# Attention scores of both KV groups in one step: one step for four matmuls, alternating between the upper and the lower rows of the TensorE array

## The chip, the cores and the metric

The kernel runs on the eight NeuronCores of one Trainium2 chip, all with the same program. The cores exchange nothing. Core c computes 2048 tokens (a quarter of one of the two sequences). The metric is the device time in microseconds (us) of the slowest core.

## The reference

A decoder block over x (2, 8192, 1024) with two gated branches. The change touches branch B only, the sliding-window attention. It has 8 query heads of 64 columns in 2 KV groups of 4 heads, a window of 128 keys, and blocks of 128 queries that each see their own key block and the one before.

```python
h = rms_norm(x, norm_gain)
pool_u, pool_z, q, k, v, attn_z, gate_logits = split(h @ w_in)
pool_branch = (pool_mix(pool_u) * pool_scale * silu(pool_z)) @ w_branch_pool
q, k = rope(q), rope(k)                                   # 8 query heads, 2 KV heads, 64 wide
s = einsum('bnqkgd,bnskd->bnkgqs', q_blocks, k_blocks_and_previous) * 64**-0.5
s = where(0 <= qpos - kpos < 128, s, -1e30)
p = softmax(concatenate([s, sink]))[..., :-1]
o = einsum('bnkgqs,bnskd->bnqkgd', p, v_blocks_and_previous)
attn_branch = (o * silu(attn_z)) @ w_branch_attn
merged = sigmoid(gate0) * pool_branch + sigmoid(gate1) * attn_branch
out = rms_norm(x + merged @ w_out, final_gain)
```

## The kernel before

A core works through its 2048 tokens in NS = 4 **blocks** s of 512 tokens, each of four **tiles** t of 128. All five engines walk the same list `order` of steps (kind, s, i). Each takes its own part of a step, in the order of the list, and waits on semaphores for what it needs. The list is made by weaving short lists of stages (`weave` takes one stage of each list in turn):

- `stages_a1`, `stages_a2`: norm and transpose (`tr`), values (`v`), projections of k and q with rotary positions (`rope`, `rot`)
- `stages_b`, the attention and the pooling mixer. `sc` is the scores: two matmuls of a [64 x 128] slice of kT with a [64 x 512] slice of qT for one KV group g. KV group 0 lies in partitions 0 to 63, group 1 in 64 to 127. After each pair ScalarE exponentiates 128 x 1024 scores into PT[g] and VectorE multiplies them by the mask. `pv` is probabilities times values. `fin` (VectorE) divides by the denominator and gates, into `go`. `got` transposes `go` on TensorE. `z`, `pz`, `pu`, `pw` are projections (8 matmuls of 512 columns; `pw` 1), `pf` the end of the pooling on VectorE; GpSimd adds the pooling windows between `pu` and `pf`
- `stages_m`: `g0`, `g1` (gates, 8 matmuls each) and `br` (4 + 4 matmuls of the branches). VectorE forms two products m0 and m1 (lines 768, 772), GpSimd adds them to mT (line 853)
- `stages_o`: `o` (output projection, 8 matmuls for half a tile), `res` (residual on VectorE, then a square on ScalarE), `epi` (final norm on VectorE, then the store). SyncE loads the rows of x for the residual of tile t + 2 into the buffer of tile t once that tile's store has landed.

The attention of block s + 1 is woven with the gates of block s; for s + 1 = 3 also with the output projection of block 2, two of its stages to one of attention.

PSUM is handed out by two rings. `one` has four slots of one bank. `two` has two slots of two banks, for `sc`, for the output of a tile's `pv` ("oa") and for the output of a tile's `o` ("y"). A `take` waits until the slot's last user is done: for "sc" its exponential, for "oa" the end of `fin`, for "y" the residual.

Of the kernel before, what the change touches and what calls it, by code (L numbers as in the profile page):

```python
# [127 lines left out]
def schedule():  # L128

    a1 = stages_a1(1)  # L130
    head = weave(stages_a1(0) + stages_a2(0))
    cut = head.index(("rot", 0, 1)) + 1
    out = [("sq", 0, -1), ("cp", 0, -1), ("tr", 0, -1)] + head[:cut] + a1[0] + head[cut:]
    b = stages_b(0)
    out += weave(b[:16], a1[1:])
    out += weave(b[16:], stages_a2(1))
    for s in range(NS - 1):
        if s + 2 < NS:
            a1 = stages_a1(s + 2)
            m = stages_m(s)  # L140
            m[6:6] = [a1[0]]
            out += weave(stages_b(s + 1), m)
            out += weave(a1[1:] + stages_a2(s + 2), stages_o(s))
        else:
            mo = stages_m(s) + stages_o(s)
            pairs = [sum(mo[i:i + 2], []) for i in range(0, len(mo), 2)]
            out += weave(stages_b(s + 1), pairs)
    return out + weave(stages_m(NS - 1)) + weave(stages_o(NS - 1))
# [96 lines left out]
def build_program():  # L245
# [25 lines left out]
    with es:  # L271
# [82 lines left out]
        def pe_program(e):  # L354
# [7 lines left out]
            for kind, s, i in order:  # L362
# [86 lines left out]
                                      start=(kc == 0), stop=(kc == 7))  # L449
                    mm.then_inc(S.zp, 1)  # L450
                elif kind == "sc":
                    n, g = 8 * s + i, i % 2
                    gt = tile_no(s, i // 2)
                    b, old = two.take(("sc", n), S.ex, n + 1)
                    if old:
                        e.wait_ge(*old)
                    e.wait_ge(S.rope, rope_no(s, 4) + 1)
                    t0 = (i // 2) * 128
                    for kb in range(2):
                        sl = (gt - 1 + kb) % 9  # L460
                        mm = e.matmul(bank(b + kb).rearrange("p (j q) -> p j q", j=4),  # L461
                                      lhsT=kT[64 * g:64 * g + 64, sl * 128:(sl + 1) * 128],
                                      rhs=qT[64 * g:64 * g + 64, :, t0:t0 + 128], start=True, stop=True)
                    mm.then_inc(S.scp, 1)
                elif kind == "pv":
                    n, g = 8 * s + i, i % 2
                    gt = tile_no(s, i // 2)
                    if g == 0:
                        oa, old = two.take(("oa", n // 2), S.go, n // 2 + 1)
                        if old:  # L470
                            e.wait_ge(*old)
                    else:
                        oa = two.at["oa", n // 2]
                    e.wait_ge(S.v, gt + 1)
                    e.wait_ge(S.pt, n + 1)
                    for j in range(4):
                        o0 = (oa + g) * 512 + j * 65
                        for kb in range(2):
                            mm = e.matmul(ps[:, o0:o0 + 65], lhsT=PT[n % 2][:, kb, j, :], rhs=vA[:, (gt - 1 + kb) % 9, g, :],  # L479
                                          start=(kb == 0), stop=(kb == 1))  # L480
                    mm.then_inc(S.pvp, 1)
                elif kind == "got":
                    n = 4 * s + i
                    b, old = one.take(("got", n), S.goT, n + 1)
                    if old:
                        e.wait_ge(*old)
                    e.wait_ge(S.go, n + 1)
                    for c in range(4):
                        mm = e.transpose(out=bank_bf(b)[:, c * 128:(c + 1) * 128], in_=go[n % 2][:, c * 128:(c + 1) * 128],
                                         identity=idb[:, :])  # L490
                    mm.then_inc(S.gotp, 1)
                elif kind == "g0":
                    m = 8 * s + i
                    b, old = one.take(("g0", m), S.g0, m + 1)
                    if old:
                        e.wait_ge(*old)
                    if m == 0:
                        e.wait_ge(S.l_ug0, 16)
                    chunk(b, C_G0 + i * 128, h, W, S.g0p)
                elif kind == "g1":  # L500
                    m = 8 * s + i
                    b, old = one.take(("g1", m), S.g1, m + 1)
                    if old:
                        e.wait_ge(*old)
                    if m == 0:
                        e.wait_ge(S.l_ug1, 16)
                    chunk(b, C_G1 + i * 128, h, W, S.g1p)
                elif kind == "br":
                    m = 8 * s + i
                    b, old = one.take(("bp", m), S.m0, m + 1)  # L510
                    if old:
                        e.wait_ge(*old)
                    if m == 0:
                        e.wait_ge(S.l_bp, 16)
                        e.wait_ge(S.l_ba, 16)
                    e.wait_ge(S.gp, 4 * s + 4)
                    for kc in range(4):
                        mm = e.matmul(bank(b), lhsT=w_bp[:, kc, i * 128:(i + 1) * 128], rhs=gpT[s % 2][:, kc, :],  # L518
                                      start=(kc == 0), stop=(kc == 3))
                    mm.then_inc(S.bpp, 1)  # L520
                    b, old = one.take(("ba", m), S.m1, m + 1)
                    if old:
                        e.wait_ge(*old)
                    e.wait_ge(S.goT, 4 * s + 4)
                    for kc in range(4):
                        mm = e.matmul(bank(b), lhsT=w_ba[:, kc, i * 128:(i + 1) * 128], rhs=goT[s % 2][:, kc, :],  # L526
                                      start=(kc == 0), stop=(kc == 3))
                    mm.then_inc(S.bap, 1)
                elif kind == "o":
                    p, half, t = 8 * s + i, i % 2, i // 2  # L530
                    if half == 0:
                        yb, old = two.take(("y", p // 2), S.res, p // 2 + 1)
                        if old:
                            e.wait_ge(*old)
                    else:
                        yb = two.at["y", p // 2]
                    if p == 0:
                        e.wait_ge(S.l_wo, 16)
                    e.wait_ge(S.mT, 8 * s + 8)
                    for kc in range(8):  # L540
                        mm = e.matmul(bank(yb + half), lhsT=mT[:, kc, t * 128:(t + 1) * 128],  # L541
                                      rhs=w_out[:, kc, half * 512:(half + 1) * 512], start=(kc == 0), stop=(kc == 7))
                    mm.then_inc(S.op, 1)
# [3 lines left out]
        def act_program(e):  # L547
            e.wait_ge(S.l_cst, 16)
            e.activation(out=esink[:, :], in_=cst[:, CS_SINK:CS_SINK + 8], func=AF.Exp).then_inc(S.esink, 1)
            for kind, s, i in order:  # L550
# [51 lines left out]
                        e.wait_ge(S.go, n)  # L602
                    e.activation(out=sz[:, :], in_=bank(one.at["z", n]), func=AF.Tanh, scale=0.5).then_inc(S.tz, 1)
                elif kind == "sc":
                    n = 8 * s + i
                    b = two.at["sc", n]
                    e.wait_ge(S.scp, n + 1)
                    if n >= 2:
                        e.wait_ge(S.pvp, n - 1)
                    e.activation(out=PT[n % 2][:, :, :, :].rearrange("p a j q -> p (a j q)"),  # L610
                                 in_=ps[:, b * 512:(b + 2) * 512], func=AF.Exp, scale=0.125).then_inc(S.ex, 1)
                elif kind == "got":
                    n = 4 * s + i
                    e.wait_ge(S.gotp, n + 1)
# [28 lines left out]
        def dve_program(e):  # L643
# [8 lines left out]
            for kind, s, i in order:  # L652
# [80 lines left out]
                    e.scalar_tensor_tensor(out=sz[:, :], in0=sz[:, :], scalar=1.0, in1=bank(one.at["z", n]), op0=ALU.add,  # L733
                                           op1=ALU.mult).then_inc(S.sz, 1)
                elif kind == "sc":
                    n = 8 * s + i
                    m0 = 256 if n < 2 else 0
                    mp = msk[:, m0:m0 + 256].rearrange("p (a q) -> p a q", a=2).unsqueeze(2).to_broadcast([128, 2, 4, 128])
                    e.wait_ge(S.ex, n + 1)
                    e.tensor_tensor(out=PT[n % 2][:, :, :, :], in0=PT[n % 2][:, :, :, :], in1=mp,  # L740
                                    op=ALU.mult).then_inc(S.pt, 1)
                elif kind == "fin":
                    n = 4 * s + i
                    oa = two.at["oa", n]
# [256 lines left out]
```

## Time and profile before

| | |
|---|---|
| time, median of 2 runs | 508.59 us (508.35 to 508.82) |
| the profiled execution's own time | 509.46 us |
| its span, slowest core (7) | 507.6 us |
| spans of the cores | 497.7 to 507.6 us |
| TensorE (PE) busy | 428.5 us, 84% |
| VectorE (DVE) busy | 247.2 us, 49% |
| ScalarE (ACT) busy | 177.8 us, 35% |
| GpSimd (POOL) busy | 142.6 us, 28% |

The span runs from the first to the last instruction of the slowest core; the time of the execution is 1.9 us longer. PEld is the loading of weights into TensorE, which overlaps the matmuls. L461 is line 461 of the kernel before. A matmul's recorded duration overlaps the next one's, so the pace of TensorE is read from starts.

### The profile page before, as it was taken

How to read it: one execution, taken by the hardware profiler on the slowest of the kernel's cores; microseconds unless marked ns; L12 is line 12 of the kernel's file. 1: busy time of each engine (PE TensorE's matmuls, PEld its weight loads, DVE VectorE, ACT ScalarE, POOL GpSimd, SP SyncE). 2: the span in 40 equal slices, each digit the busy share in tenths (PEclk: the TensorE clock that was granted, in tenths of full speed). 3: DMA queues.
4: the chain of work that ended last, by engine and by line, in shares of the span. 5: the costliest groups of instructions: out<-in, count | busy, mean ns of one | idle time of the engine just before them, and what ended most of it. 6: DMA issues, size and time to landing. Idle time of an engine off the chain costs nothing.

```text
span 507.6 us, 7513 instructions; the slowest of 8 cores (497.7 to 507.6 us)
## 1 busy us (share of the span) xinstructions
PE 428.5 (84%) x2322; PEld 197.0 (39%) x2322; DVE 247.2 (49%) x351; ACT 177.8 (35%) x283; POOL 142.6 (28%) x202
## 2 busy tenths in 40 slices
PE   0086788879999998999999989999999677999860
PEld 0072344334444444444444445444444233444320
DVE  1041566756465726485666446653534364423232
ACT  2441544532473424223654242332323131322110
POOL 5200341520235312122345132113241412222121
PEclk9997889989999999999999999999999798999995
DMA  8999179999003000351040002320000013400032
GB/s 167 244 217 187 28 173 183 164 172 182 1 23 144 2 2 0 130 202 43 0 167 1 2 0 112 137 85 1 2 1 0 1 41 129 163 0 1 0 134 114
DMA packets 18773, 42.59 MB, mean 84 GB/s; under 512 B 1328, under 2 KB 7088, under 8 KB 18736
## 3 DMA queue, kind: packets, MB, share of 16 engines
q0 software_dynamic: 11824, 21.63, 21.4%
q1 hardware_dynamic: 6912, 20.49, 12.2%
q8 instruction: 20, 0.33, 0.3%
q14 instruction: 17, 0.14, 0.1%
HBM read 46.97 MB, written 8.39 MB: 109 GB/s over the span
## 4 chain that ended last, share of the span: by engine, by line
PE 65%; DMA 11%; DVE 8%; POOL 6%; issue 5%; ACT 3%; DVEq 0%; ACTq 0%; POOLq 0%; SPq 0%
PE ps L357 35%; DMA sb_w_in<-w_in_l 8%; PE ps L541 6%; PE ps L518 5%; PE ps L526 5%; PE ps L448 4%; PE ps L461 3%; PE ps L399 2%; DVE sb_x L780 2%; DMA sb_x<-x_c 2%; PE ps L479 1%; POOL sb_mT L853 1%; ACT sb_junko L638 1%; DMA out_c<-sb_x 1%; DVE sb_x L788 1%
## 5 line engine op out<-in xcount | busy, mean ns | idle before, releaser
L357 PE MATMUL ps<-sb_hT,sb_w_in 128*128 128x512 bf16 (+1 forms) x968 | 221.6, 378 | 4.3 <-DMA sb_w_in<-w_in_l 4.3
L357 PEld LDWEIGHTS ps<-sb_hT,sb_w_in 128*128 128x128 bf16 x968 | 91.5, 99 | 116.7 <-issue 22.7
L853 POOL TENSOR_TENSOR sb_mT<-sb_sg 128x512 bf16<-128x512 f32 x32 | 43.2, 1349 | 137.0 <-DVE sb_sg L772 137.0
L541 PE MATMUL ps<-sb_w_out,sb_mT 128*128 128x512 bf16 x256 | 62.5, 393 | 11.6 <-POOL sb_mT L853 6.5
L768 DVE SCALAR_TENSOR_TENSOR sb_sg<-sb_sg,ps 128x512 f32<-128x512 f32 x32 | 21.9, 683 | 54.4 <-PE ps L518 53.2
L625 ACT ACTIVATE sb_sg<-ps 128x512 f32<-128x512 f32 x32 | 19.1, 596 | 76.2 <-POOL sb_mT L853 61.3
L740 DVE TENSOR_TENSOR sb_PT<-sb_PT,sb_msk 128x1024 bf16<-128x1024 bf16 x32 | 26.2, 819 | 39.0 <-ACT sb_PT L610 38.9
L541 PEld LDWEIGHTS ps<-sb_w_out,sb_mT 128*128 128x128 bf16 x256 | 24.7, 100 | 42.6 <-issue 18.9
L610 ACT ACTIVATE sb_PT<-ps 128x1024 bf16<-128x1024 f32 x32 | 32.8, 1023 | 23.8 <-PE ps L461 23.6
L638 ACT ACTIVATE sb_junko<-sb_x 128x1024 bf16<-128x1024 f32 x16 | 16.9, 1057 | 67.2 <-DVE sb_x L780 67.2
L788 DVE SCALAR_TENSOR_TENSOR sb_x<-sb_x,sb_sto,sb_fg 128x1024 f32<-128x1024 f32 x16 | 20.5, 1284 | 32.5 <-POOL sb_sto L861 32.5
L371 PE MATMUL ps<-sb_idb,sb_xs 128*128 128x128 bf16 x136 | 12.1, 245 | 26.9 <-ACT sb_xs L565 26.8
L518 PE MATMUL ps<-sb_gpT,sb_w_bp 128*128 128x512 bf16 x128 | 32.9, 379 | 0.0
L526 PE MATMUL ps<-sb_goT,sb_w_ba 128*128 128x512 bf16 x128 | 32.8, 379 | 0.0
L448 PE MATMUL ps<-sb_w_in,sb_hT 128*128 128x512 bf16 x128 | 31.0, 386 | 0.0
L661 DVE TENSOR_TENSOR sb_hT<-ps,sb_cst 128x1024 bf16<-128x1024 bf16 x17 | 20.4, 1219 | 21.2 <-PE ps L371 21.0
L399 PE MATMUL ps<-sb_qf,sb_rm 128*128 128x512 f32 (+1 forms) x42 | 22.7, 628 | 6.4 <-ACT sb_qf L575 6.4
L631 ACT ACTIVATE sb_sg<-ps 128x512 f32<-128x512 f32 x32 | 19.1, 597 | 25.3 <-PE ps L357 25.3
L780 DVE SCALAR_TENSOR_TENSOR sb_x<-ps,sb_x 128x1024 f32<-128x1024 f32 x16 | 19.5, 1222 | 13.8 <-PE ps L541 9.4
L677 DVE TENSOR_TENSOR sb_tf<-ps,sb_sn 128x512 f32<-128x512 f32 x20 | 13.7, 687 | 24.8 <-PE ps L399 24.8
L772 DVE SCALAR_TENSOR_TENSOR sb_sg<-sb_sg,ps 128x512 f32<-128x512 f32 x32 | 21.9, 684 | 3.5 <-PE ps L526 3.4
L565 ACT ACTIVATE sb_xs<-sb_x,sb_sta 128x1024 bf16<-128x1024 f32 x17 | 19.2, 1143 | 10.3 <-POOL sb_sta L821 9.8
(68 smaller groups left out, 433.3 us busy)
## 6 DMA issues: line engine op xcount, KB each, us to landing
sb_x<-x_c SPq DMA_DIRECT2D x32, 512.0 KB, 5.8
out_c<-sb_x POOLq DMA_DIRECT2D x16, 512.0 KB, 3.0
sb_w_in<-w_in_l POOLq DMA_DIRECT2D x4, 1024.0 KB, 42.5
sb_w_in<-w_in_l POOLq DMA_DIRECT2D x2, 2048.0 KB, 41.5
sb_w_out<-w_out_l POOLq DMA_DIRECT2D x1, 2048.0 KB, 57.5
sb_cs<-cosT SPq DMA_DIRECT2D x4, 256.0 KB, 5.6
sb_sn<-sinT SPq DMA_DIRECT2D x4, 256.0 KB, 5.8
sb_w_bp<-w_bp_l POOLq DMA_DIRECT2D x1, 1024.0 KB, 16.9
```

Of the source, the lines that this page charges most:

```text
L357: mm = e.matmul(bank(slot, n), lhsT=w_in[:, kc, c0:c0 + 128], rhs=h[:, kc, 0:n], start=(kc == 0), stop=(kc == 7))
L399: e.matmul(bank(b, n), lhsT=rm[:, :], rhs=qf[r % 2][:, 0:n], start=True, stop=True).then_inc(S.rot, 1)
L448: mm = e.matmul(bank(b), lhsT=h[:, kc, i * 128:(i + 1) * 128], rhs=w_in[:, kc, C_Z:C_Z + 512], start=(kc == 0), stop=(kc == 7))
L518: mm = e.matmul(bank(b), lhsT=w_bp[:, kc, i * 128:(i + 1) * 128], rhs=gpT[s % 2][:, kc, :], start=(kc == 0), stop=(kc == 3))
L526: mm = e.matmul(bank(b), lhsT=w_ba[:, kc, i * 128:(i + 1) * 128], rhs=goT[s % 2][:, kc, :], start=(kc == 0), stop=(kc == 3))
L541: mm = e.matmul(bank(yb + half), lhsT=mT[:, kc, t * 128:(t + 1) * 128], rhs=w_out[:, kc, half * 512:(half + 1) * 512], start=(kc == 0), st ...
L610: e.activation(out=PT[n % 2][:, :, :, :].rearrange("p a j q -> p (a j q)"), in_=ps[:, b * 512:(b + 2) * 512], func=AF.Exp, scale=0.125).th ...
L638: e.activation(out=junko[:, :], in_=xb[sl][:, :], func=AF.Square, accum_out=sto[:, n % 2:n % 2 + 1]).then_inc(S.osq, 1)
L740: e.tensor_tensor(out=PT[n % 2][:, :, :, :], in0=PT[n % 2][:, :, :, :], in1=mp, op=ALU.mult).then_inc(S.pt, 1)
L780: e.scalar_tensor_tensor(out=xb[sl][:, :], in0=ps[:, y * 512:(y + 2) * 512], scalar=0.5, in1=xb[sl][:, :], op0=ALU.mult, op1=ALU.add).then ...
L788: e.scalar_tensor_tensor(out=xb[sl][:, :], in0=xb[sl][:, :], scalar=sto[:, n % 2:n % 2 + 1], in1=fg[:, :], op0=ALU.mult, op1=ALU.mult).the ...
L853: e.tensor_tensor(out=mT[:, i, :], in0=sg0[:, :], in1=sg1[:, :], op=ALU.add).then_inc(S.mT, 1)
```

## The change

A tile's two `sc` steps, one for each KV group with other steps between, become one step `sc`. It takes both slots of the ring `two` and issues four matmuls in the order key block 0 group 0, key block 0 group 1, key block 1 group 0, key block 1 group 1. ScalarE does both exponentials in a row at this step, and VectorE both mask products. For t > 0 the step stands behind `z`, `got` and `pf` of its stage, where before the first of the pair stood ahead of them. In the last weave (block 3) an empty stage of `stages_o` is dropped, so other `o` steps fall into pairs.

```diff
     for t in range(4):
-        one = [("sc", s, 2 * t)]
-        if t > 0:
-            one += [("z", s, t), ("got", s, t - 1), ("pf", s, t)]
-        steps.append(one)
-        two = [("sc", s, 2 * t + 1)]
-        if t > 0:
-            two += [("pz", s, t), ("pw", s, t)]
-        steps.append(two)
+        one = [("z", s, t), ("got", s, t - 1), ("pf", s, t)] if t > 0 else []
+        steps.append(one + [("sc", s, t)])
+        steps.append([("pz", s, t), ("pw", s, t)] if t > 0 else [])
         steps.append([("pv", s, 2 * t)] + ([("pu", s, t + 1)] if t < 3 else []))
         steps.append([("pv", s, 2 * t + 1), ("fin", s, t)])
...
-            mo = stages_m(s) + stages_o(s)
+            mo = stages_m(s) + stages_o(s)[1:]
...
                 elif kind == "sc":
-                    n, g = 8 * s + i, i % 2
-                    gt = tile_no(s, i // 2)
-                    b, old = two.take(("sc", n), S.ex, n + 1)
-                    if old:
-                        e.wait_ge(*old)
+                    n = 8 * s + 2 * i
+                    gt = tile_no(s, i)
                     e.wait_ge(S.rope, rope_no(s, 4) + 1)
-                    t0 = (i // 2) * 128
+                    banks = []
+                    for g in range(2):
+                        b, old = two.take(("sc", n + g), S.ex, n + g + 1)
+                        if old:
+                            e.wait_ge(*old)
+                        banks.append(b)
                     for kb in range(2):
                         sl = (gt - 1 + kb) % 9
-                        mm = e.matmul(bank(b + kb).rearrange("p (j q) -> p j q", j=4),
-                                      lhsT=kT[64 * g:64 * g + 64, sl * 128:(sl + 1) * 128],
-                                      rhs=qT[64 * g:64 * g + 64, :, t0:t0 + 128], start=True, stop=True)
-                    mm.then_inc(S.scp, 1)
+                        for g in range(2):
+                            mm = e.matmul(bank(banks[g] + kb).rearrange("p (j q) -> p j q", j=4),
+                                          lhsT=kT[64 * g:64 * g + 64, sl * 128:(sl + 1) * 128],
+                                          rhs=qT[64 * g:64 * g + 64, :, i * 128:(i + 1) * 128], start=True, stop=True)
+                            if kb == 1:
+                                mm.then_inc(S.scp, 1)
...
                 elif kind == "sc":
-                    n = 8 * s + i
-                    b = two.at["sc", n]
-                    e.wait_ge(S.scp, n + 1)
-                    if n >= 2:
-                        e.wait_ge(S.pvp, n - 1)
...
+                    for g in range(2):
+                        n = 8 * s + 2 * i + g
+                        b = two.at["sc", n]
+                        e.wait_ge(S.scp, n + 1)
+                        if n >= 2:
+                            e.wait_ge(S.pvp, n - 1)
```

How the change moves instructions is shown at three places. The line numbers behind `pe_program`'s `sc` shift by one, those ahead of it by five: L461 is L459 after, L357 L352, L448 L443, L489 L488, L518 and L526 L517 and L525, L479 L478, L541 L540, L780 and L788 L779 and L787.

TensorE in a middle tile of block 1, before: L461 are scores, L448 `z`, L489 `got`, L518 and L526 `br`, L357 `pz`, L439 `pw`, L479 `pv`.

```order
L461 MATMUL ps<-sb_qT,sb_kT 128x512 x2
L448 MATMUL ps<-sb_w_in,sb_hT 128x512 x8
L489 MATMUL ps<-sb_idb,sb_go 128x128 x4
L518 MATMUL ps<-sb_gpT,sb_w_bp 128x512 x4
L526 MATMUL ps<-sb_goT,sb_w_ba 128x512 x4
L461 MATMUL ps<-sb_qT,sb_kT 128x512 x2
L357 MATMUL ps<-sb_hT,sb_w_in 128x512 x8
L439 MATMUL ps<-sb_pooled,sb_pw 128x512
L479 MATMUL ps<-sb_vA,sb_PT 128x65 x8
```

The same place on TensorE after.

```order
L443 MATMUL ps<-sb_w_in,sb_hT 128x512 x8
L488 MATMUL ps<-sb_idb,sb_go 128x128 x4
L459 MATMUL ps<-sb_qT,sb_kT 128x512 x4
L517 MATMUL ps<-sb_gpT,sb_w_bp 128x512 x4
L525 MATMUL ps<-sb_goT,sb_w_ba 128x512 x4
L352 MATMUL ps<-sb_hT,sb_w_in 128x512 x8
L434 MATMUL ps<-sb_pooled,sb_pw 128x512
L478 MATMUL ps<-sb_vA,sb_PT 128x65 x8
```

The four score matmuls stand together behind `got`, and `z` is no longer behind a pair of them.

TensorE at the end of the last weave, before: L541 are the eight `o` steps of block 2, between the scores, `z`, `got`, `pz` and `pw` and both `pv` of tile 3 of block 3.

```order
L541 MATMUL ps<-sb_w_out,sb_mT 128x512 x8
L461 MATMUL ps<-sb_qT,sb_kT 128x512 x2
L448 MATMUL ps<-sb_w_in,sb_hT 128x512 x8
L489 MATMUL ps<-sb_idb,sb_go 128x128 x4
L541 MATMUL ps<-sb_w_out,sb_mT 128x512 x16
L461 MATMUL ps<-sb_qT,sb_kT 128x512 x2
L357 MATMUL ps<-sb_hT,sb_w_in 128x512 x8
L439 MATMUL ps<-sb_pooled,sb_pw 128x512
L541 MATMUL ps<-sb_w_out,sb_mT 128x512 x16
L479 MATMUL ps<-sb_vA,sb_PT 128x65 x8
```

The same place on TensorE after, as far as the second `pv` and the last `got`.

```order
L540 MATMUL ps<-sb_w_out,sb_mT 128x512 x16
L443 MATMUL ps<-sb_w_in,sb_hT 128x512 x8
L488 MATMUL ps<-sb_idb,sb_go 128x128 x4
L459 MATMUL ps<-sb_qT,sb_kT 128x512 x4
L540 MATMUL ps<-sb_w_out,sb_mT 128x512 x16
L352 MATMUL ps<-sb_hT,sb_w_in 128x512 x8
L434 MATMUL ps<-sb_pooled,sb_pw 128x512
L540 MATMUL ps<-sb_w_out,sb_mT 128x512 x16
L478 MATMUL ps<-sb_vA,sb_PT 128x65 x8
L540 MATMUL ps<-sb_w_out,sb_mT 128x512 x16
L478 MATMUL ps<-sb_vA,sb_PT 128x65 x8
L488 MATMUL ps<-sb_idb,sb_go 128x128 x4
```

The two halves of a tile's `o` now follow each other, and the last `o` stands ahead of the second `pv` instead of behind it.

VectorE at the same place, before: L780 is `res` and L788 `epi` of block 2, L751 to L762 `fin` of tile 3 of block 3.

```order
L788 SCALAR_TENSOR_TENSOR sb_x<-sb_x,sb_sto,sb_fg 128x1024
L751 TENSOR_TENSOR sb_den<-ps,sb_esink 128x8
L754 RECIPROCAL sb_rden<-sb_den 128x8
L758 TENSOR_TENSOR sb_sz<-sb_sz,sb_rden 128x512
L762 TENSOR_TENSOR sb_go<-ps,sb_sz 128x512
L780 SCALAR_TENSOR_TENSOR sb_x<-ps,sb_x 128x1024
```

VectorE at the same place after.

```order
L787 SCALAR_TENSOR_TENSOR sb_x<-sb_x,sb_sto,sb_fg 128x1024
L779 SCALAR_TENSOR_TENSOR sb_x<-ps,sb_x 128x1024
L750 TENSOR_TENSOR sb_den<-ps,sb_esink 128x8
L753 RECIPROCAL sb_rden<-sb_den 128x8
L757 TENSOR_TENSOR sb_sz<-sb_sz,sb_rden 128x512
L761 TENSOR_TENSOR sb_go<-ps,sb_sz 128x512
```

The residual of the last tile of block 2 has moved from behind the last `fin` to ahead of it.

## Rows read from the trace of the kernel before

**Rows 1.** Busy time by stage, core 7: window, length, then busy us and instructions by engine.

```profile
60.00:119.00 59.00, 51.06 (x311) 24.09 (x310) 40.13 (x69) 23.34 (x35) 18.53 (x23) 0.93 0.94 163
119.00:192.00 73.00, 72.94 (x406) 32.58 (x405) 40.59 (x63) 31.77 (x48) 23.59 (x28) 1.00 0.17 50
```

**Rows 2.** Line L461, core 7: durations in ns min/median/max, first and last start, forms.

```profile
L461 PEld LDWEIGHTS ps<-sb_qT,sb_kT x64: 92/95/111, 67.2 to 412.7; 64*128 64x128 bf16 x64
L461 PE MATMUL ps<-sb_qT,sb_kT x64: 376/386/631, 67.2 to 412.9; 64*128 64x512 bf16 x64
```

**Rows 3.** Timeline, core 7, block 1, middle tile: start us, us, engine, instruction.

```profile
135.52 1.89 PE L357 MATMUL ps<-sb_hT,sb_w_in 128*128 128x512 bf16 x8
...
137.34 0.60 PE L461 MATMUL ps<-sb_qT,sb_kT 64*128 64x512 bf16 x2
...
137.88 1.90 PE L448 MATMUL ps<-sb_w_in,sb_hT 128*128 128x512 bf16 x8
...
139.61 0.39 PE L489 MATMUL ps<-sb_idb,sb_go 128*128 128x128 bf16 x4
...
140.42 0.59 ACT L617 ACTIVATE sb_goT<-ps 128x512 bf16<-128x512 bf16 x1
...
142.41 1.02 ACT L610 ACTIVATE sb_PT<-ps 128x1024 bf16<-128x1024 f32 x1 [1.40 <-PE ps L461]
142.43 0.68 DVE L772 SCALAR_TENSOR_TENSOR sb_sg<-sb_sg,ps 128x512 f32<-128x512 f32 x1
...
143.54 1.53 DVE L740 TENSOR_TENSOR sb_PT<-sb_PT,sb_msk 128x1024 bf16<-128x1024 bf16 x1 [0.43 <-ACT sb_PT L610]
```

**Rows 4.** Line L740 (the mask product), core 7, columns as in rows 2.

```profile
L740 DVE TENSOR_TENSOR sb_PT<-sb_PT,sb_msk x32: 679/692/1529, 69.9 to 414.6; 128x1024 bf16<-128x1024 bf16 x32
```

**Rows 5.** Timeline, core 7, block 0: its waits for `go` and for the pooling.

```profile
92.78 0.38 PE L489 MATMUL ps<-sb_idb,sb_go 128*128 128x128 bf16 x4 [1.31 <-DVE sb_go L762]
...
105.92 0.17 DVE L713 TENSOR_TENSOR sb_pooled<-sb_pA,sb_pu 128x16 bf16<-128x16 f32 x1
106.02 0.69 DVE L740 TENSOR_TENSOR sb_PT<-sb_PT,sb_msk 128x1024 bf16<-128x1024 bf16 x1
...
106.24 0.59 PE L439 MATMUL ps<-sb_pooled,sb_pw 128*128 128x512 bf16 x1 [2.60 <-DVE sb_pooled L713]
106.61 1.09 PE L479 MATMUL ps<-sb_vA,sb_PT 128*128 128x65 bf16 x16
```

**Rows 6.** Timeline, core 7, end of the last weave.

```profile
400.34 3.57 PE L541 MATMUL ps<-sb_w_out,sb_mT 128*128 128x512 bf16 x8 [4.14 <-POOL sb_mT L853]
...
410.89 1.89 PE L541 MATMUL ps<-sb_w_out,sb_mT 128*128 128x512 bf16 x8 [1.58 <-DVE sb_x L780]
...
413.10 1.28 DVE L788 SCALAR_TENSOR_TENSOR sb_x<-sb_x,sb_sto,sb_fg 128x1024 f32<-128x1024 f32 x1 [2.46 <-POOL sb_sto L861]
...
418.38 0.33 SPq L909 DMA_DIRECT2D sb_x<-x_c  x1
...
419.08 2.90 PE L541 MATMUL ps<-sb_w_out,sb_mT 128*128 128x512 bf16 x8 [2.00 <-DVE sb_x L780]
...
426.19 1.89 PE L541 MATMUL ps<-sb_w_out,sb_mT 128*128 128x512 bf16 x8 [1.58 <-DVE sb_x L780]
...
431.94 0.27 PE L489 MATMUL ps<-sb_idb,sb_go 128*128 128x128 bf16 x2 [1.89 <-DVE sb_go L762]
```

**Rows 7.** DMA issues of this stretch, core 7: queue, count, KB, median us to landing.

```profile
sb_x<-x_c SPq DMA_DIRECT2D x4, 512.0 KB, 3.3
```

**Rows 8.** Windows of this stretch, core 7; third from last is the granted clock.

```profile
399.50:406.00 6.50, 5.66 (x13) 1.58 (x14) 0.43 (x1) 0.98 (x1) 0.69 (x1) 0.50 0.01 3
...
420.00:423.00 3.00, 3.00 (x15) 1.35 (x14) 1.28 (x1) 0.04 (x1) 0.74 (x2) 0.50 0.30 115
```

**Rows 9.** The same stretch on core 0, its first `o` and its `got`.

```profile
393.19 3.28 PE L541 MATMUL ps<-sb_w_out,sb_mT 128*128 128x512 bf16 x8 [4.13 <-POOL sb_mT L853]
...
421.76 0.38 PE L489 MATMUL ps<-sb_idb,sb_go 128*128 128x128 bf16 x4 [1.90 <-DVE sb_go L762]
```

More of the change, by code:

```diff
@@ L604, in act_program @@
                 elif kind == "sc":
-                    n = 8 * s + i
-                    b = two.at["sc", n]
-                    e.wait_ge(S.scp, n + 1)
-                    if n >= 2:
-                        e.wait_ge(S.pvp, n - 1)
-                    e.activation(out=PT[n % 2][:, :, :, :].rearrange("p a j q -> p (a j q)"),
-                                 in_=ps[:, b * 512:(b + 2) * 512], func=AF.Exp, scale=0.125).then_inc(S.ex, 1)
+                    for g in range(2):
[4 more added lines that the diff above has]
+                            e.wait_ge(S.pvp, n - 1)
+                        e.activation(out=PT[g][:, :, :, :].rearrange("p a j q -> p (a j q)"),
+                                     in_=ps[:, b * 512:(b + 2) * 512], func=AF.Exp, scale=0.125).then_inc(S.ex, 1)
                 elif kind == "got":
@@ L735, in dve_program @@
                 elif kind == "sc":
-                    n = 8 * s + i
-                    m0 = 256 if n < 2 else 0
+                    m0 = 256 if s == 0 and i == 0 else 0
                     mp = msk[:, m0:m0 + 256].rearrange("p (a q) -> p a q", a=2).unsqueeze(2).to_broadcast([128, 2, 4, 128])
-                    e.wait_ge(S.ex, n + 1)
-                    e.tensor_tensor(out=PT[n % 2][:, :, :, :], in0=PT[n % 2][:, :, :, :], in1=mp,
-                                    op=ALU.mult).then_inc(S.pt, 1)
+                    for g in range(2):
+                        e.wait_ge(S.ex, 8 * s + 2 * i + g + 1)
+                        e.tensor_tensor(out=PT[g][:, :, :, :], in0=PT[g][:, :, :, :], in1=mp, op=ALU.mult).then_inc(S.pt, 1)
                 elif kind == "fin":
```

## The prediction

> **What bounds the kernel now.** I read the busy time by stage first. From 119 to 192 us TensorE is busy for 72.94 of 73 us [rows 1]: the weave of block 1's attention with block 0's gates is limited by TensorE alone. Block 2 (231 to 297 us) looks the same, and so does block 3 up to 396 us. There each microsecond taken off TensorE comes off the time. In block 0 (60 to 119 us) it has 51.06 of 59 us, the other engines take turns in holding it up, and the waits decide. The second view is the timeline around the scores. The third is the end of the last weave, where TensorE waits five times [rows 6]. It ends at the `got` of 431.94 us; behind that only dense gates and the last output projection follow, which the change doesn't touch.
>
> **What a score step costs.** TensorE's pace is 1.73 us for 8 matmuls of 512 columns, 0.216 each (137.88 to 139.61 us [rows 3]). The eight matmuls that start at 135.52 would let the next start at 137.25. The scores start at 137.34 and the step after them at 137.88. So the step takes 0.63 us, of which its two matmuls are 0.43: 0.20 us go at its two edges, where TensorE passes from 128 rows to 64 and back. A tile has two such steps, 1.26 us.
>
> **The new step, part by part.** (a) One pair of edges instead of two saves 0.20 us a tile for certain. (b) The four matmuls: no row shows two on different halves of the array. From above, they run one after another: 4 x 0.216 = 0.87, the step 1.07 us, 0.19 saved. From below, each pair runs at once: 0.43, the step 0.63 us, 0.63 saved. Worse still, each change of half could cost what the edges cost: 4 x 0.216 + 4 x 0.20 = 1.66 us, 0.40 lost. [...] That gives 0.20 + 0.43 + 0.10 = 0.73, so 0.53 us saved a tile. The reason to take overlap is that the two halves share neither rows of the array, nor partitions of SBUF, nor banks of PSUM.
>
> [...]
>
> (c) **Where it counts.** Eleven tiles lie in dense stretches (blocks 1 and 2, and tiles 0 to 2 of block 3): 11 x 0.53 = 5.8 us.
>
> (d) **New waits in blocks 1 and 2.** On VectorE both mask products now stand ahead of `br`'s m0 and m1, and TensorE needs m0 to get a bank of the ring `one` back, for `pu` in tile 1 and `g0` in tile 2. Counted from `got` (139.61): the copy of goT ends at 1.4 us (140.42 + 0.59 [rows 3]); two exponentials of 1.02 bring 3.5; a mask product of 0.69 [rows 4] 4.2; m0 of 0.68 4.9. TensorE comes to that bank after 0.22 + 0.73 + 1.73 + 1.73 + 0.22 = 4.6 us in tile 2, and behind one `pv` at 4.9 in tile 1. So 0.3 us of waiting, and more where a mask product runs slow beside GpSimd (1.53 [rows 3, 4]). I take 0.5 us a block, 1.0 in all. In block 3 the gates stand between and cover it. The wait of `got` for `go` has less cover than before (the first score pair is gone from ahead of it), but g1 and `z`, 3.46 us, still stand there, against some 3.3 for `fin`. That costs nothing while it holds; at most 0.3 us a tile if not. Net for (c) and (d): -4.8 us.
>
> (e) **Block 0.** In tiles 1 and 2 TensorE waits for `go` anyway (1.31 us at 92.78 [rows 5]), so a saving ahead of that wait is lost in it. In tile 3 TensorE waits 2.60 us for the pooling [rows 5]. The mask product at 106.02 was then the only one left; now both stand behind `pf`. The second `pv` can start 2 x 0.61 us after 106.09, at 107.4, where before both were issued together at 106.61 and the second at 106.84: +0.6 us. Tile 2 has the same in small, +0.2. Together +0.8.
>
> (f) **The end of the last weave.** The `o` steps, the scores and `pv` share two slots. I count from the first `o` (400.34 [rows 6]), at half clock for its first 5.8 us as before [rows 8]. The two halves of `o` end at 6.3, `z` at 8.0, `got` at 8.3, the scores at 9.0. ScalarE has the residual's square, `z` and `got` ahead, so the first exponential ends at 11.4. The next `o` needs that slot: TensorE waits 2.4 us. Two `o`, `pz`, `pw` and two `o` end at 20.3, `pv` at 20.6. The next `o` waits for the residual of tile 2, which waits for its x: the `epi` of tile 0 ends at 14.4, and from the end of an `epi` to the landed x it is 7.3 us (414.38 to 418.38, plus 3.3 [rows 6, 7]). So the residual runs 21.5 to 22.8: a wait of 2.3. Two `o` and `pv` end at 26.6. Now `got` needs `fin`, which stands behind the residual of tile 3 on VectorE, and that needs x, 28.1 us (the second `epi` ends at 21.2). Residual 1.3 and `fin` 2.2 give 31.6. TensorE waits 5.1 us, and `got` ends at 32.0. Before it was 432.3 - 400.34 = 32.0. So the waits are moved and the sum stays: 0. [...] The shorter waits of 1.58 and 2.00 together had one fall behind them too, at 420 us. Of 3.0 us at 0.50 half are lost, 1.5, with its edges 1.7. I take one fall more: +1.7. The bounds are 0 and two falls.
>
> **Sum.** -4.8 + 0.8 + 1.7 = -2.3 us. The profiled execution's own time goes from 509.46 to 507.2; that execution was 0.9 above the median of its runs, so the forecast is 508.59 - 2.3 = **506.3 us**. Its own range is 504.8 to 508.
>
> **Rivals.**
> 1. *The four matmuls don't overlap.* For it: no row shows it; the matmuls before are dispatched strictly in turn. Against: nothing shared. The saving is 11 x 0.19 = 2.1, the waits of (d) shrink to 0.4: -1.7 + 0.8 + 1.7 = +0.8, **509.4 us**.
> 2. *The end of the weave costs more than the scores give (slower).* On core 0 the same stretch took from 393.19 to 422.1, 28.9 us [rows 9], as its clock was low for only some 3 us of it. There the chain of `epi`, store, load of x, residual and `fin` would end about 30.5 us after the first `o`: +1.6. With two falls of the clock, 3.4, it costs 5.0: -4.8 + 0.8 + 5.0 = +1.0, **509.6 us**. It decides once the stretch loses more than 4.0 us. For it: x is on the path, where before it landed 3 us early. Against: core 7 is the slowest, and its stretch has slack.
> 3. *The end costs nothing* (the fall of the clock of 420 us vanishes for the new one): **504.6 us**.
> [...]
> 5. *Each change of half drains the array.* The step is 1.66 us: 11 x 0.40 = 4.4, + 0.8 + 1.7: **515.5 us**. Against it: within the step of before, the two matmuls cost no more than their pace. [...]
>
> **Chances.** Forecast 0.40, rival 1 0.20, rival 2 0.17, rival 3 0.12, rival 4 0.07, rival 5 0.04. Faster and slower cases thus hold about 0.6 and 0.4, and all lie close. The range takes in the forecast with both ends of (d) and (f) and rivals 1 to 4, with 1.4 us more for two of them at once and for another core becoming the slowest: **502.5 to 511.0 us**. 2%, about what a measurement of this kernel can tell from no change, is 10.2 us. Faster by more needs all unknowns at their best twice over: 0.02. Slower by more needs rival 5 and more: 0.03. Within 2%: 0.95.
>
> **What the changed profile would show.** Step (b): between the end of `got` and the start of the next 128-row matmul 0.73 us if right, 1.07 for rival 1, 1.66 for rival 5, and the second matmul starting about 0.1 us after the first. Step (d): short waits of L352 for m0 (L767) in tiles 1 and 2 of blocks 1 and 2. Step (e): the last `pv` of block 0 behind the second mask product. Step (f): waits of the output projection for an exponential (L540, about 2.4 us) and of the last `got` for `go` (about 5 us), then a stretch at 0.50 clock. What would make it all wrong: a wait of scores for `res` in the shared ring, or block 0's shift changing which clock falls it meets, each worth 1.7 us.

## The result

The changed kernel takes 511.43 us (median of 23 runs), the kernel before 507.90 (22 runs). The ratio, which unlike the medians leaves disturbed runs out, is 1.0085, 95% interval 1.006 to 1.011: **slower by 0.85%**, some 4.3 us. I had forecast a gain of 2.3.

The stages show where it went. Their bounds are starts read in the timeline of each core: the first `z`, the first scores of block 1, the first `o` of block 0, and so on. Each entry is the median of eight cores, in us. The last `got` is taken at its last matmul. Ahead of the first `z` all engines walk the same steps as before, so that part, 56 to 63 us before and 59 to 63 after, is left out.

| stage | before | after | difference |
|---|---|---|---|
| first `z` to block 1's scores (block 0) | 62.9 | 67.1 | +4.2 |
| weave of block 1, to the first `o` | 66.7 | 64.7 | -2.0 |
| `o` of block 0, to block 2's scores | 39.2 | 38.7 | -0.5 |
| weave of block 2 | 66.7 | 64.7 | -2.0 |
| `o` of block 1, to block 3's scores | 40.3 | 40.6 | +0.3 |
| weave of block 3, to the first `o` of block 2 | 60.5 | 58.7 | -1.8 |
| end of the last weave, to the last `got` | 28.8 | 32.9 | +4.1 |
| gates of block 3, to its first `o` | 44.0 | 45.4 | +1.4 |
| rest | 31.7 | 31.6 | -0.1 |

The dense stretches gain 5.8 us. Block 0 and the end of the last weave lose 9.7.

**The score step.** Timeline of the changed kernel, core 4, middle tile of block 1: start us, us, engine, instruction.

```profile
141.79 0.39 PE L488 MATMUL ps<-sb_idb,sb_go 128*128 128x128 bf16 x4
...
142.11 0.11 PEld L459 LDWEIGHTS ps<-sb_qT,sb_kT 64*128 64x128 bf16 x4
...
142.11 0.60 PE L459 MATMUL ps<-sb_qT,sb_kT 64*128 64x512 bf16 x4
142.65 1.04 PE L517 MATMUL ps<-sb_gpT,sb_w_bp 128*128 128x512 bf16 x4
```

Four matmuls now cover the same 0.60 us that two covered [rows 3], and the next step starts 0.54 us after the first of them, as it did after two. With the edge ahead of it (0.10) the step takes 0.64 us. Its weight loads are as long as before (median 93 ns on this core, 95 before [rows 2]), but they lie side by side: all four within 0.11 us.

**Block 0 and the granted clock.** Windows of busy time on core 4: window, length, busy us by engine, and third from last the granted clock. First the kernel before: block 0 from its first scores, the end of the last weave, and the gates behind it.

```profile
62.40:120.50 58.10, 49.98 (x306) 24.04 (x310) 39.82 (x67) 23.43 (x35) 16.49 (x21) 0.97 1.04 177
...
394.00:422.80 28.80, 21.51 (x106) 8.85 (x109) 13.40 (x17) 7.18 (x11) 4.05 (x9) 0.95 0.22 84
422.80:466.80 44.00, 41.49 (x192) 18.81 (x194) 13.15 (x18) 11.08 (x19) 11.45 (x11) 1.00 0.12 42
```

The same three stretches of the changed kernel, then two windows inside block 0 and one behind the last `got`.

```profile
66.50:130.40 63.90, 52.23 (x306) 24.84 (x312) 40.16 (x67) 23.11 (x35) 16.43 (x21) 0.89 0.96 170
...
397.60:431.10 33.50, 23.46 (x106) 10.20 (x109) 14.29 (x18) 7.88 (x13) 4.79 (x11) 0.86 0.24 91
431.10:476.30 45.20, 42.52 (x192) 19.10 (x193) 12.25 (x17) 10.16 (x17) 10.71 (x9) 0.97 0.07 27
82.20:85.20 3.00, 2.78 (x8) 1.07 (x8) 2.26 (x6) 1.79 (x2) 0.61 (x1) 0.50 1.09 175
95.80:98.90 3.10, 3.10 (x9) 1.14 (x8) 2.37 (x6) 1.86 (x2) 0.55 (x1) 0.50 1.07 174
430.40:433.40 3.00, 2.33 (x9) 1.19 (x11) 1.59 (x2) 0.60 (x1) 1.05 (x2) 0.50 0.34 132
```

The work is the same; the clock is not. It stands at 0.50 right behind two waits for `go` and behind the last one. TensorE's waits in block 0 on core 4 before (idle time and its releaser in brackets; `hT` is the transposed input of the next block):

```profile
64.92 0.61 PE L408 MATMUL ps<-sb_w_in,sb_hT 128*128 128x128 bf16 x8 [1.38 <-DVE sb_hT L661]
...
75.53 0.38 PE L489 MATMUL ps<-sb_idb,sb_go 128*128 128x128 bf16 x4 [1.40 <-DVE sb_go L762]
...
87.44 0.38 PE L489 MATMUL ps<-sb_idb,sb_go 128*128 128x128 bf16 x4 [1.32 <-DVE sb_go L762]
...
100.91 0.38 PE L439 MATMUL ps<-sb_pooled,sb_pw 128*128 128x512 bf16 x1 [2.61 <-DVE sb_pooled L713]
```

And after:

```profile
69.42 0.61 PE L403 MATMUL ps<-sb_w_in,sb_hT 128*128 128x128 bf16 x8 [1.81 <-DVE sb_hT L661]
...
71.75 1.01 PE L403 MATMUL ps<-sb_w_in,sb_hT 128*128 128x128 bf16 x8 [1.28 <-DVE sb_hT L661]
...
80.88 0.38 PE L488 MATMUL ps<-sb_idb,sb_go 128*128 128x128 bf16 x4 [2.04 <-DVE sb_go L761]
...
82.98 2.34 PE L352 MATMUL ps<-sb_hT,sb_w_in 128*128 128x512 bf16 x5 [0.22 <-issue]
...
94.57 0.38 PE L488 MATMUL ps<-sb_idb,sb_go 128*128 128x128 bf16 x4 [1.95 <-DVE sb_go L761]
...
95.53 3.50 PE L352 MATMUL ps<-sb_hT,sb_w_in 128*128 128x512 bf16 x8
...
104.00 0.38 PE L488 MATMUL ps<-sb_idb,sb_go 128*128 128x128 bf16 x4 [0.73 <-DVE sb_go L761]
...
109.25 0.56 PE L434 MATMUL ps<-sb_pooled,sb_pw 128*128 128x512 bf16 x1 [2.48 <-DVE sb_pooled L713]
```

The waits for `go` that were 1.40 and 1.32 us are about 2 us, because a score pair no longer stands ahead of them. There is a third of 0.73, and a second one for hT. The eight `pz` matmuls behind the wait of 1.95 us take 3.50 us instead of 1.89. In block 0 the clock falls three or four times on every core, before it fell none to two times. Two of the falls stand behind the waits for `go` of about 2 us; on core 7 the first of these waits is only 1.47 us, and there a fall ahead of it lasts twice as long instead. The third stands behind the wait for the pooling, on all eight cores, before on three. On the cores with four, the first stands behind the waits for hT. The wait for the pooling has not grown (2.3 to 2.5 us, before 2.6 to 2.8). So here the length of a wait by itself did not decide whether the clock fell; what does, no run shows. Before, block 0 took 61.6 us on cores without a fall, 62.9 with one, 64.1 to 64.2 with two: 1.3 us a fall.

**The end of the last weave.** The changed kernel, core 4; TensorE and VectorE.

```profile
408.56 5.30 PE L540 MATMUL ps<-sb_w_out,sb_mT 128*128 128x512 bf16 x16 [2.28 <-ACT sb_PT L610]
...
421.28 3.61 PE L540 MATMUL ps<-sb_w_out,sb_mT 128*128 128x512 bf16 x16 [1.77 <-DVE sb_x L779]
...
427.37 1.23 DVE L779 SCALAR_TENSOR_TENSOR sb_x<-ps,sb_x 128x1024 f32<-128x1024 f32 x1 [2.60 <-DMA sb_x<-x_c]
428.51 0.16 DVE L750 TENSOR_TENSOR sb_den<-ps,sb_esink 128x8 f32<-128x8 f32 x1
...
430.85 0.58 PE L488 MATMUL ps<-sb_idb,sb_go 128*128 128x128 bf16 x4 [5.71 <-DVE sb_go L761]
```

These are the waits of step (f), at its places and nearly its sizes (2.4, 2.3 and 5.1 there): for the exponential, for the residual, and for `go`. The clock falls behind the first (0.50 from 409.8 to 413.0 us; two `o` in 5.30 us instead of the 3.61 at the second) and behind the last (0.50 in the window at 430.40 above). The last residual waits for its x, and `fin` stands behind it.

### The profile page after: what moved, and what is told of

The parts are those of the page before. It is cut to its first block, busy times and chain, and to the rows that moved or that the text cites. A ratio compares the mean times of both kernels' runs of the same rounds, so it can differ in the third digit from the quotient of the medians.

```text
span 508.5 us, 7453 instructions; the slowest of 8 cores (502.9 to 508.5 us)
## 1 busy us (share of the span) xinstructions
PE 420.7 (83%) x2278; PEld 198.9 (39%) x2322; DVE 244.2 (48%) x351; ACT 175.4 (34%) x283; POOL 140.7 (28%) x202
## 4 chain that ended last, share of the span: by engine, by line
PE 51%; DMA 14%; DVE 11%; issue 9%; POOL 8%; ACT 5%; DVEq 0%; ACTq 0%; POOLq 0%; SPq 0%
PE ps L352 30%; DMA sb_w_in<-w_in_l 8%; PE ps L517 5%; PE ps L525 5%; DMA sb_x<-x_c 4%; PE ps L443 3%; DMA out_c<-sb_x 3%; PE ps L540 3%; DVE sb_x L779 2%; DVE sb_x L787 2%; POOL sb_mT L852 2%; PE ps L394 1%; ACT sb_junko L638 1%; PE ps L478 1%; POOL sb_sto L860 1%
## 5 line engine op out<-in xcount | busy, mean ns | idle before, releaser
L352 PE MATMUL ps<-sb_hT,sb_w_in 128*128 128x512 bf16 (+1 forms) x941 | 223.9, 385 | 6.2 <-DMA sb_w_in<-w_in_l 3.3
L352 PEld LDWEIGHTS ps<-sb_hT,sb_w_in 128*128 128x128 bf16 x968 | 93.6, 101 | 120.7 <-issue 27.7
L852 POOL TENSOR_TENSOR sb_mT<-sb_sg 128x512 bf16<-128x512 f32 x32 | 41.5, 1296 | 142.8 <-DVE sb_sg L771 142.8
L540 PE MATMUL ps<-sb_w_out,sb_mT 128*128 128x512 bf16 x246 | 61.6, 399 | 11.2 <-POOL sb_mT L852 6.5
L540 PEld LDWEIGHTS ps<-sb_w_out,sb_mT 128*128 128x128 bf16 x256 | 25.4, 102 | 43.2 <-issue 19.6
L787 DVE SCALAR_TENSOR_TENSOR sb_x<-sb_x,sb_sto,sb_fg 128x1024 f32<-128x1024 f32 x16 | 20.5, 1283 | 26.0 <-POOL sb_sto L860 26.0
L517 PE MATMUL ps<-sb_gpT,sb_w_bp 128*128 128x512 bf16 x127 | 32.7, 379 | 0.2 <-issue 0.2
L525 PE MATMUL ps<-sb_goT,sb_w_ba 128*128 128x512 bf16 x126 | 32.4, 379 | 0.0
L779 DVE SCALAR_TENSOR_TENSOR sb_x<-ps,sb_x 128x1024 f32<-128x1024 f32 x16 | 19.6, 1223 | 24.3 <-PE ps L540 16.7
L610 ACT ACTIVATE sb_PT<-ps 128x1024 bf16<-128x1024 f32 x32 | 31.1, 1029 | 0.2
L443 PE MATMUL ps<-sb_w_in,sb_hT 128*128 128x512 bf16 x124 | 30.0, 379 | 0.2
L394 PE MATMUL ps<-sb_qf,sb_rm 128*128 128x512 f32 (+1 forms) x42 | 21.7, 603 | 6.1 <-ACT sb_qf L574 6.1
L740 DVE TENSOR_TENSOR sb_PT<-sb_PT,sb_msk 128x1024 bf16<-128x1024 bf16 x32 | 21.6, 689 | 9.2 <-ACT sb_PT L610 8.6
```

Of the source, the lines that this page charges most:

```text
L352: mm = e.matmul(bank(slot, n), lhsT=w_in[:, kc, c0:c0 + 128], rhs=h[:, kc, 0:n], start=(kc == 0), stop=(kc == 7))
L394: e.matmul(bank(b, n), lhsT=rm[:, :], rhs=qf[r % 2][:, 0:n], start=True, stop=True).then_inc(S.rot, 1)
L443: mm = e.matmul(bank(b), lhsT=h[:, kc, i * 128:(i + 1) * 128], rhs=w_in[:, kc, C_Z:C_Z + 512], start=(kc == 0), stop=(kc == 7))
L610: e.activation(out=PT[g][:, :, :, :].rearrange("p a j q -> p (a j q)"), in_=ps[:, b * 512:(b + 2) * 512], func=AF.Exp, scale=0.125).then_i ...
L779: e.scalar_tensor_tensor(out=xb[sl][:, :], in0=ps[:, y * 512:(y + 2) * 512], scalar=0.5, in1=xb[sl][:, :], op0=ALU.mult, op1=ALU.add).then ...
L787: e.scalar_tensor_tensor(out=xb[sl][:, :], in0=xb[sl][:, :], scalar=sto[:, n % 2:n % 2 + 1], in1=fg[:, :], op0=ALU.mult, op1=ALU.mult).the ...
```

## The experiments

Ratios are to the kernel before, in runs on the same chip, with the 95% interval. The stage lengths are medians of eight cores as above; they differ by 0.1 us from run to run where no fall of the clock lies in them, and are the sharper measure. In five runs (block 0 as before, added matmuls in block 0, the residual behind `fin`, added matmuls at the last `got`, both mends) the ratio fell below the range I expected, and by some 2 to 4 us more than the stages account for. The time is that of the slowest core, which has more falls than the median one (granted clock after the change 0.950 on core 4, 0.957 in the median); whether that is the reason I haven't shown, and the argument rests on the stages.

**Scores without alternation.** Edit:

```diff
-                    for kb in range(2):
-                        sl = (gt - 1 + kb) % 9
-                        for g in range(2):
+                    for g in range(2):
+                        for kb in range(2):
+                            sl = (gt - 1 + kb) % 9
```

> The changed kernel with its four score matmuls in another order: both of group 0, then both of group 1, so that no two neighbours lie on different halves of the array but one. Theory 'the pairs overlap': the step goes from 0.63 to about 0.63 + 2 x 0.216 = 1.06 us (the two in the middle may still overlap: 0.85), so the 12 tiles of the dense stretches lose 2.6 to 5 us and the kernel is 0.5 to 1.0% slower than the changed one, ratio to the kernel before 1.014 to 1.019. Rival 'the gain of the dense stretches comes from the joined step alone (one pair of edges less, z moved)': the ratio stays at 1.0085 and the blocks 1 to 3 keep their length.

Measured: 1.0069 (1.0044 to 1.0095); blocks 1 to 3 are 64.7, 64.7 and 58.7 us, as in the changed kernel. Timeline, core 4:

```profile
141.13 0.61 PE L459 MATMUL ps<-sb_qT,sb_kT 64*128 64x512 bf16 x4
141.67 1.04 PE L517 MATMUL ps<-sb_gpT,sb_w_bp 128*128 128x512 bf16 x4
```

Still 0.54 us for four: my theory's price did not come, and the rival's numbers did. But the run did not test what it was meant to. The trace's records of the single matmuls show that on the engine the pairs stayed. Only a group's second matmul (key block 1) raises a semaphore, and in all 16 steps of all eight cores the two that raise none start first: here at 141.128 and 141.135 us, the other two at 141.354 and 141.361. So the two groups alternated as in the changed kernel, and the overlap stayed open. The next run takes it away.

**Both groups on the lower rows.** Edit:

```diff
-                                          lhsT=kT[64 * g:64 * g + 64, sl * 128:(sl + 1) * 128],
-                                          rhs=qT[64 * g:64 * g + 64, :, i * 128:(i + 1) * 128], start=True, stop=True)
+                                          lhsT=kT[0:64, sl * 128:(sl + 1) * 128],
+                                          rhs=qT[0:64, :, i * 128:(i + 1) * 128], start=True, stop=True)
```

> The changed kernel with both groups' score matmuls on the lower rows: group 1 uses the operands of group 0 (so the scores of group 1 are left out; the work is the same in kind and number). Theory 'the gain is the overlap of matmuls on different halves': no pair overlaps, the step goes from 0.63 to 0.20 + 4 x 0.216 = 1.06 us, and block 3 (three tiles, no waits) goes from 58.7 to 60.0 us, blocks 1 and 2 from 64.7 to 66.0 to 66.4 each, which is nearly the kernel before (66.7 and 60.5); ratio to before 1.012 to 1.018. Rival 'the joined step alone': 64.7 and 58.7 stay.

Measured: 1.0158 (1.0113 to 1.0203); blocks 1 to 3 are 65.9, 65.9 and 60.0 us. Timeline, core 4:

```profile
124.99 1.03 PE L459 MATMUL ps<-sb_qT,sb_kT 64*128 64x512 bf16 x4
125.96 1.90 PE L352 MATMUL ps<-sb_hT,sb_w_in 128*128 128x512 bf16 x8
```

0.97 us instead of 0.54. On every core the second matmul starts 3 to 6 ns after the first in the changed kernel, and at least 0.215 us after it here. The difference of 0.43 is two matmuls of 0.216, and three tiles of it are the 1.3 us of block 3. **The overlap of matmuls on different halves of the array is shown**, and most of the gain is this: 1.3 of 1.8 us in block 3. The other 0.5 (60.5 to 60.0) I put down to the pair of edges saved in each tile, an estimated 3 x 0.20 us by (a).

**Mask products behind `br`** (on top of the version with both mends, below, so that its stages compare with 64.7). Edit:

```diff
+    for b in (1, 2):
+        for t in (1, 2):
+            k = out.index(("sc", b, t))
...
+            out.insert(k + 2, ("mk", b, t))
...
+                    if kind == "sc" and s in (1, 2) and i in (1, 2):
+                        continue
```

> The run with both mended, and in tiles 1 and 2 of blocks 1 and 2 the two mask products of VectorE stand behind br's m0 and m1 instead of ahead of them. Theory 'the waits for m0 take 0.5 us a block of the gain' (term d): blocks 1 and 2 go from 64.7 to 64.1 or 64.2 us each, 1.1 us in all, ratio 0.982 to 0.984 where the run with both mended had 0.9846. Rival 'the rest is in other waits, or the masks now come too late for pv': 64.7 stays or grows.

Measured: 0.9819 (0.9782 to 0.9856); blocks 1 and 2 take 64.1 us each. So the place of the mask products costs 0.6 us a block. In the changed kernel the list of TensorE's waits on core 4 has most of it, in us in total, times and longest:

```profile
PE ps L352 <- DVE sb_sg L767: 0.9, 2, 0.4
```

That is one wait of 0.44 us a block, in tile 2; in this run there is none. The interval of the ratio doesn't part this run from the one with both mends; the stage length does. It has the lowest time of all versions: 499.95 us, 1.8% under the kernel before.

**Block 0 as before.** Edit, with the old single step under the name `s1` on three engines:

```diff
+        if s == 0:
+            first = [("z", s, t), ("got", s, t - 1), ("pf", s, t)] if t > 0 else []
+            steps.append([("s1", s, 2 * t)] + first)
+            steps.append([("s1", s, 2 * t + 1)] + ([("pz", s, t), ("pw", s, t)] if t > 0 else []))
...
```

> The changed kernel with block 0 written as before: two single score steps a tile, in their old places; blocks 1 to 3 as changed. Theory 'block 0 lost 4 us to the new order': 4 us come back, ratio to before 1.000 to 1.002, and the clock falls of 77 to 110 us are as few as before. Rival 'the falls of the clock in block 0 are chance and come with any shift': the time stays within 1 us of the changed kernel, ratio 1.006 to 1.010.

Measured: 0.995 (0.9923 to 0.9977); block 0 takes 63.0 us instead of 67.1, and its falls are none to two a core again. The order of block 0 costs the 4 us, and the falls are no chance.

**Matmuls into the waits of block 0.** Is it the waiting or the clock? Edit, ahead of the wait for `go`:

```diff
+                    if s == 0 and i < 3:
+                        for k in range(8):
+                            e.matmul(bank(b), lhsT=w_in[:, k % 8, C_Z:C_Z + 128], rhs=h[:, k % 8, 0:W],
+                                     start=(k == 0), stop=(k == 8 - 1))
                     e.wait_ge(S.go, n + 1)
```

> The changed kernel with eight additional matmuls of 512 columns (1.73 us, results overwritten) ahead of each of the three waits of block 0 in which TensorE waits about 2 us for go; nothing else is changed, and the waits of the other engines stay. Theory 'the clock': TensorE stays at work where it stood still, the falls of the clock that follow these waits go, and block 0 shortens by 2.5 to 3.5 us although work is added: ratio 1.002 to 1.004. Rival 'the waits themselves': the block stays as long or grows by up to 1 us (the third wait was only 0.7 us), ratio 1.0085 to 1.011.

Measured: 0.9962 (0.9943 to 0.9982), 1.2% less than the changed kernel's ratio although 24 matmuls were added. Block 0 takes 63.3 us instead of 67.1; on the four cores without a fall, 62.7 to 62.9. Core 6, TensorE and then the windows:

```profile
76.03 1.89 PE L488 MATMUL ps<-sb_hT,sb_w_in 128*128 128x512 bf16 x8
78.23 0.38 PE L492 MATMUL ps<-sb_idb,sb_go 128*128 128x128 bf16 x4 [0.31 <-DVE sb_go L765]
...
88.10 1.89 PE L488 MATMUL ps<-sb_hT,sb_w_in 128*128 128x512 bf16 x8
90.22 0.38 PE L492 MATMUL ps<-sb_idb,sb_go 128*128 128x128 bf16 x4 [0.23 <-DVE sb_go L765]
```

```profile
75.00:85.00 10.00, 9.66 (x60) 4.54 (x59) 6.39 (x13) 4.35 (x7) 2.18 (x3) 1.00 1.07 189
85.00:95.00 10.00, 9.64 (x62) 4.31 (x61) 8.34 (x16) 4.18 (x6) 4.36 (x5) 1.00 1.04 159
```

Both `got` still wait for `go`, so they start no earlier, but TensorE stays at 1.00. Behind the waits with added matmuls no core has a fall, and one has a fall behind the wait for the pooling. That wait is now 1.5 to 1.7 us, as the third group of added matmuls runs past its wait of 0.73. Hence of the 4.2 us lost in block 0 some 3 are the clock's, and the remaining 1.1 to 1.3 (62.7 to 62.9 against 61.6, both without a fall) are the waits and steps themselves. On core 4 the waits for `go` grew by 2.0 us and those for hT by 1.7, and the four score steps gave back 2.5.

**The residual behind the last `fin`.** Edit:

```diff
+    out.remove(("res", 2, 3))
+    out.insert(out.index(("fin", 3, 3)) + 1, ("res", 2, 3))
```

> The changed kernel with one step moved in the list: the residual of the last tile of block 2 stands behind the last fin of block 3, as before the change, instead of ahead of it; TensorE's order is that of the changed kernel. Theory 'the last got waits for go because fin stands behind a residual that waits for its x': the wait of 5.7 us falls to about 2 us, the end of the last weave shortens by 3 to 4 us, the fall of the clock behind it goes (1.5 us), ratio to before about 1.000 (0.998 to 1.002). Rival 'the two slots are what holds it up': the waits move to the other places of the stretch, ratio 1.006 to 1.0085.

Measured: 0.9946 (0.993 to 0.9963); the end of the last weave 30.0 us instead of 32.9, the gates behind it 44.0 instead of 45.4. Core 7:

```profile
408.50 5.30 PE L542 MATMUL ps<-sb_w_out,sb_mT 128*128 128x512 bf16 x16 [2.28 <-ACT sb_PT L612]
...
421.22 3.61 PE L542 MATMUL ps<-sb_w_out,sb_mT 128*128 128x512 bf16 x16 [1.78 <-DVE sb_x L781]
...
427.53 0.38 PE L490 MATMUL ps<-sb_idb,sb_go 128*128 128x128 bf16 x4 [2.45 <-DVE sb_go L763]
```

The two waits for slots stay, the wait for `go` falls from 5.71 to 2.45. One step in VectorE's order was worth 4.3 us by the stages. The rival, that the two slots hold it up, falls with this.

**Matmuls into the last wait for `go`.** The edit is that of block 0, for `s == 3 and i == 3` and 24 matmuls.

> The changed kernel with 24 additional matmuls of 512 columns (5.2 us, results overwritten) ahead of the wait of the last got of block 3, in which TensorE stands for 5.7 us. Theory 'the clock': the wait stays (32.9 us to the got) but the fall behind it goes, and the gates that follow take 44.0 us instead of 45.4: ratio 1.003 to 1.006. Rival 'not the clock': 45.4 stays, ratio 1.007 to 1.009.

Measured: 1.0014 (0.9991 to 1.0038); the end of the last weave stays at 33.0 us, the gates behind it take 44.0 instead of 45.4. Behind that wait no core's clock falls, where in the changed kernel all eight do. So the 1.4 us are the clock's, and 2.9 of the weave's 4.1 the order's.

**Both mends together** (block 0 as before, residual behind `fin`).

> Block 0 as before the change and the residual behind the last fin, both edits of the two runs before together. If the losses of block 0 and of the end of the last weave are separate, they add up: block 0 63.0 us (before 62.9), the end of the last weave 30.0 us, and the gain of blocks 1 to 3 stays (64.7, 64.7, 58.7 us against 66.7, 66.7, 60.5), in all 4.6 us under the kernel before, ratio 0.989 to 0.992. Rival 'they share a cause, such as the shift of one clock fall': no more than one of the two gains shows, ratio 0.994 to 0.996.

Measured: 0.9846 (0.9807 to 0.9885); block 0 63.0, blocks 1 to 3 64.7, 64.7 and 58.7, the end 30.3, the gates 44.0 us. The losses were separate and both come back, that of the weave but for 1.5 us. The time gains more (1.5%) than the sum of the stage medians, -4.3 us; the rest I can't place.

**The last tile as before too.** Edit: `if s == 0 or (s, t) == (3, 3)` for the single steps, and `stages_o` with its empty stage.

> Single score steps in block 0 and in tile 3 of block 3, and stages_o with its empty stage, so that the end of the last weave is that of the kernel before; the other 11 tiles as changed. Theory 'the end loses by the shared slots and the wait for the exponential even with fin in front': 28.8 us instead of 30.0, the rest as in the run with both mended, ratio 0.986 to 0.989, 1.2 us under it. Rival 'the 1.2 us come from the clock alone': the end stays near 30, ratio as that run.

Measured: 0.9879 (0.9844 to 0.9914); the end 29.7 us, not 28.8. The two cores whose clock was at 0.50 for 3.4 us at its start took 28.8 and 28.9, the others, at 0.50 for 6.8 us, 29.7 to 30.1. In the run with both mends two cores likewise took 28.7. My theory falls here: the shared slots cost nothing that the clock at the first `o` doesn't. This order is no faster.

**And matmuls into the shorter waits of block 0**: six ahead of the waits of 1.4 and 1.3 us, on top of that kernel.

> The kernel of the run before with six additional matmuls (1.3 us, results overwritten) ahead of the waits for go in tiles 1 and 2 of block 0, where the kernel before waits 1.4 and 1.3 us. Theory 'the clock': the falls of block 0 (0 to 2 a core) get fewer, block 0 takes 61.6 us, its length without a fall, instead of 63.0, ratio 0.983 to 0.987. Rival 'these waits are too short to matter': block 0 stays at 63, the ratio is that of the run before.

Measured: 0.9897 (0.9848 to 0.9945); block 0 63.2 us instead of 64.0 in the run before, but 63.0 in the run with both mends, which had no such matmuls. Falls still came, none to two a core, the first of them behind other waits. This is inconclusive, and no gain.

## Why the prediction was wrong

- **What bounds the kernel** was right for the dense stretches: what came off TensorE came off the time, -5.8 us.
- **(a) to (c), the step**: the overlap was right, the saving sized too small. I took 0.20 + 0.43 + 0.10 = 0.73 us for the step, it is 0.64. No run shows the 0.10 us, my allowance for the second half's weights: the four loads lie within 0.11 us, and the second matmul starts 3 to 6 ns after the first. Rivals 1 and 5 fell. The step of full overlap, 0.63 us by (b), was right to 0.01; in the chances that is rival 4. Block 3 shows the bare gain: 1.8 us for three tiles, 0.6 each.
- **(d), waits for m0**: right in size, 0.6 us a block against 0.5 taken. The wait stands in tile 2 (0.44 us); the one I had in tile 1 isn't there.
- **(e), block 0: the step that failed first.** I had +0.8 and it was +4.2. I wrote that a saving ahead of the wait for `go` is lost in it, and stopped there. Some 3.0 us of it are the clock's, which fell three or four times a core instead of none to two. The other 1.2 us are waits that grew, among them those for hT, which (e) doesn't have. I had priced a fall at the end of the weave and had not asked the same question in block 0, though its rows stood there.
- **(f), the end of the weave: the step that failed with it.** The waits were right, and the length of the changed stretch nearly: 32.0 us and 1.7 for the fall of the clock behind it, measured 32.9 and 1.4. That one more fall comes there was my estimate; it came on all eight cores. Wrong is the length that I took off. On core 7 the stretch took 32.0 us before, but there the clock had already fallen twice [rows 8]; six of eight cores took 28.8, with one fall. So the cost was 5.5 us (4.1 and 1.4), not 1.7, and 3.2 of the 3.8 us that I missed are this baseline. Core 7, the slowest, was the one with the most falls, and so no baseline. Of the rest, part is my arithmetic: the second `epi` at 21.2 and 7.3 us to the landed x give 28.5, not 28.1 (and the first, 14.4 and 7.3, give 21.7, not 21.5). On core 4 the last residual could start only 29.8 us after the first `o`.
- Rival 2, the slower one, took the right baseline (28.9 us on core 0) and nearly had the cost of the end (5.0 against 5.5). Its 509.6 us lacks what block 0 lost beyond 0.8, +3.4.
- The forecast of 506.3 us was thus wrong in sign, and the range, 502.5 to 511.0, ended just below the measured 511.4.

## What to carry to other kernels

In this kernel matmuls on different halves of the array run at once when they stand next to each other (four in 0.54 us, against 0.97 on one half), so look for the gain in bringing them together, and then at what the moved step used to cover: here two waits that grew from some 1.3 to 2 us had a fall of TensorE's clock behind them, at 1.3 us a time, besides the wait itself. When a step moves, go through each engine's list for what now stands behind what, above all a short step that TensorE waits for behind a long one that waits for a transfer. Take stage lengths from all cores, not from the slowest, which here owed its place to falls of the clock (core 7 before: 0.961 over its span, the others 0.967 to 0.977).

## What the hardware showed that I had not expected

The order in which the program lists the four matmuls didn't matter. With both of group 0 first, four still took 0.54 us from the first start to the next step, where four on one half took 0.97, and the trace has the third in program order starting 0.22 us ahead of the second. Whether TensorE changed the order or something ahead of it did, no run here shows. Matmuls added to a wait made the kernel faster: 24 of them, 5.2 us of work, shortened block 0 by 3.8 us. And in block 0 falls to 0.50 stood behind waits of only 2 us, while before the change five of eight cores came through one of 2.6 to 2.8 us without a fall.
